# Latent and differential heads: products with the values one slot behind the turning of the probabilities, and the keys' latent root behind the first queries

### What is the reference?

```python
def dense_attention(q, k, v, scale):
    B, S, H, dq = q.shape
    dv = v.shape[-1]
    nq = S // Q_BLOCK
    kf = k.astype(jnp.float32).transpose(0, 2, 1, 3)
    vf = v.astype(jnp.float32).transpose(0, 2, 1, 3)
    qb = q.astype(jnp.float32).transpose(0, 2, 1, 3).reshape(B, H, nq, Q_BLOCK, dq).transpose(2, 0, 1, 3, 4)

    def block(qi):
        s = jnp.einsum("bhqd,bhkd->bhqk", qi, kf) * scale
        return jnp.einsum("bhqk,bhkd->bhqd", jax.nn.softmax(s, axis=-1), vf)

    o = lax.map(block, qb)
    return o.transpose(1, 0, 3, 2, 4).reshape(B, S, H * dv)

def diff_attention(q, k, v, lam):
    B, S, H, _, dh = q.shape
    dv = v.shape[-1]
    nq = S // Q_BLOCK
    kf = k.astype(jnp.float32).transpose(0, 2, 3, 1, 4)
    vf = v.astype(jnp.float32).transpose(0, 2, 1, 3)
    qb = q.astype(jnp.float32).transpose(0, 2, 3, 1, 4).reshape(B, H, 2, nq, Q_BLOCK, dh).transpose(3, 0, 1, 2, 4, 5)

    def block(qi):
        s = jnp.einsum("bhcqd,bhckd->bhcqk", qi, kf) * (dh ** -0.5)
        a = jax.nn.softmax(s, axis=-1)
        return jnp.einsum("bhqk,bhkd->bhqd", a[:, :, 0] - lam * a[:, :, 1], vf)

    o = lax.map(block, qb)
    return o.transpose(1, 0, 3, 2, 4).reshape(B, S, H, dv)

def mixer_ab(x, cos_a, sin_a, cos_b, sin_b, w_in, q_norm, w_q_up, kv_norm, w_kv_up, w_out):
    B, S, _ = x.shape
    h = x @ w_in
    o1 = A_WIDTH
    o2 = 2 * A_WIDTH
    o3 = 3 * A_WIDTH
    o4 = o3 + B_Q_LORA
    o5 = o4 + B_KV_LORA
    shape_a = (B, S, A_HEADS, A_HEAD_DIM)
    qa = apply_rope(h[..., :o1].reshape(shape_a), cos_a, sin_a, A_ROT)
    ka = apply_rope(h[..., o1:o2].reshape(shape_a), cos_a, sin_a, A_ROT)
    va = h[..., o2:o3].reshape(shape_a)
    out_a = dilated_mixture(qa, ka, va).astype(x.dtype)
    cq = rms_norm(h[..., o3:o4], q_norm, RMS_EPS)
    qb = (cq @ w_q_up).reshape(B, S, B_HEADS, B_NOPE + B_ROPE)
    q_pe = apply_rope(qb[..., B_NOPE:], cos_b, sin_b, B_ROPE)
    qb = jnp.concatenate([qb[..., :B_NOPE], q_pe], axis=-1)
    ckv = rms_norm(h[..., o4:o5], kv_norm, RMS_EPS)
    kv = (ckv @ w_kv_up).reshape(B, S, B_HEADS, B_NOPE + B_V)
    k_pe = apply_rope(h[..., o5:].reshape(B, S, 1, B_ROPE), cos_b, sin_b, B_ROPE)
    kb = jnp.concatenate([kv[..., :B_NOPE], jnp.broadcast_to(k_pe, (B, S, B_HEADS, B_ROPE))], axis=-1)
    vb = kv[..., B_NOPE:]
    out_b = dense_attention(qb, kb, vb, (B_NOPE + B_ROPE) ** -0.5).astype(x.dtype)
    return jnp.concatenate([out_a, out_b], axis=-1) @ w_out

...
def mixer_c(x, cos_c, sin_c, w_qkv, lam_params, subln, w_out, lambda_init):
    ...
    o = diff_attention(q, k, v, lam)
    o = rms_norm(o, subln, LN_EPS) * (1.0 - lambda_init)
    return o.reshape(B, S, C_MIX).astype(x.dtype) @ w_out
```

### What does the change do?

For latent and differential heads the four turnings of a head stay in their slot and its four products with the values move to the next slot, where `in_turn` orders them with the turnings of the next head: product, product, turning, product, turning, product, turning, turning. There is one slot more in both loops, and the projections of the output that fill the last slots are divided over it. The values of a head are turned later (latent: a slot later; differential: 18 weight tiles later). Mixture heads keep turnings and products in one slot, and their stream starts at 0.12 of the slot, not 0.05. `norm_latents` becomes `first_latent`: gains and squares of the keys' latent come first, then the split of the queries' latent and the root of its mean square, then the rotated key and the split of the keys' latent; the root of the keys' mean square is taken after the three weight tiles of the first queries.

```diff
--- before.py
+++ after.py
@@ -367,9 +367,9 @@
         p.free[src] = (("swapped", *key), ("rot_cos", *key))
         p.split(dst_op, dst_i, dst_home, s1, (("rot_add", *key),), dst_free)
 
-    def head_values(key, src, src_after, parts, free):
-
-        b, before = p.bank(0, 2, ("v_lo", *key, len(parts) - 1))
+    def head_values(key, src, src_after, parts, free, first_bank=(0, 2)):
+
+        b, before = p.bank(*first_bank, ("v_lo", *key, len(parts) - 1))
         p.add("head_values", *key, bank=b, buf=src, before=src_after, before_bank=before, arg=parts,
               before_tmp=sum((p.take(("vv", k), *free(k)) for k, _ in parts), ()))
         p.free[src] = p.free.get(src, ()) + (("v_turned", *key),)
@@ -675,23 +675,30 @@
         waiting()
         yield
 
-    def times_values(unit, units, probs, vv, first, last, room, bank_free):
-
-        moved = []
-        for ct in range(8):
-            if ct < 4:
-                key = (unit, ct)
-                b, before = p.bank(5, 7, ("lo", "pt", key))
-                p.add("turn", unit, ct, n=ct, bank=b, buf=tuple(probs), before_bank=before, before=units)
-                dst = room[ct]
-                p.split("pt", key, dst, ("bank", b), (("turned", unit, ct),), (("pv", unit, ct),), lo="dve")
-                moved.append(dst)
-            else:
-                c = ct - 4
-                before = p.this_bank(7, *bank_free) if c == 0 and first else ()
-                p.add("pv", unit, c, n=c, buf=moved[c], tmp=vv, before_bank=before, first=first and c == 0,
-                      last=last and c == 3)
+    def turn_probs(unit, units, probs, room):
+
+        for ct in range(4):
+            b, before = p.bank(5, 7, ("lo", "pt", (unit, ct)))
+            p.add("turn", unit, ct, n=ct, bank=b, buf=tuple(probs), before_bank=before, before=units)
+            p.split("pt", (unit, ct), room[ct], ("bank", b), (("turned", unit, ct),), (("pv", unit, ct),), lo="dve")
             yield
+
+    def times_values(unit, vv, first, last, room, bank_free):
+
+        for c in range(4):
+            before = p.this_bank(7, *bank_free) if c == 0 and first else ()
+            p.add("pv", unit, c, n=c, buf=room[c], tmp=vv, before_bank=before, first=first and c == 0, last=last and c == 3)
+            yield
+
+    def in_turn(pvs, turns):
+
+        for stream in (pvs, pvs, turns, pvs, turns, pvs, turns, turns):
+            if stream is not None:
+                next(stream, None)
+                yield
+        for stream in (pvs, turns):
+            if stream is not None:
+                yield from stream
 
     def qkv_of(prefix, n, op, src, dst, dst_free, values, s0, s1):
         banks = {}
@@ -727,9 +734,14 @@
 
         return (("lo", "ab_att", i // 2),)
 
+    def mixture_room(i):
+        return [*pt, h[7] if i < 8 else a[6]]
+
+    def mixture_turns(i):
+        return turn_probs(i, (("probs", i, 3),), t[4 * (i % 2):4 * (i % 2) + 4], mixture_room(i))
+
     def mixture_values(i):
-        yield from times_values(i, (("probs", i, 3),), t[4 * (i % 2):4 * (i % 2) + 4], i % 2, i % 2 == 0, i % 2 == 1,
-                                [*pt, h[7] if i < 8 else a[6]], out_free(i))
+        yield from times_values(i, i % 2, i % 2 == 0, i % 2 == 1, mixture_room(i), out_free(i))
         if i % 2:
             p.split("ab_att", i // 2, h[i // 2], ("bank", 7), (("pv", i, 3),), (("tile", "ab_w_out", 7),), lo="dve")
 
@@ -753,26 +765,28 @@
 
     lat_free = lambda i: (("tile", "ab_q_up", 7),) if i < QL else (("tile", "ab_kv_up", 7),)
 
-    def norm_latents():
+    def first_latent():
+
+
         kpe = QL + KVL
-        p.add("rotate_kpe", buf=m[kpe], tmp=m[6], before=(("latent", kpe),), before_tmp=p.take(m[6], ("kpe_rot",)))
+        for i in range(QL, QL + KVL):
+            gain_latent(kv_mom, i, ("kv_norm", i - QL))
         for i in range(QL):
             p.split("lat", i, a[i], m[i], (("gain_latent", i),), lat_free(i), lo="pool" if i % 2 else "dve")
         yield
+        q_mom.root(p.bank(0, 2, ("rstd", "q_lat")), 1.0 / Q_LORA, RMS_EPS, frees=(("q_up_in", 7),), over=B_DIM, step=m[6])
+        yield
+        p.add("rotate_kpe", buf=m[kpe], tmp=m[6], before=(("latent", kpe),), before_tmp=p.take(m[6], ("kpe_rot",)))
         for i in range(QL, QL + KVL):
-            gain_latent(kv_mom, i, ("kv_norm", i - QL))
             p.split("lat", i, a[i], m[i], (("gain_latent", i),), lat_free(i), lo="pool" if i % 2 else "dve")
-            yield
         p.split("lat", kpe, a[kpe], m[kpe], (("kpe_rot",),), (("kpe_copied", 1, 1),), lo="dve", rows=slice(B_NOPE, B_DIM))
         p.free[m[kpe]] = (("hi", "lat", kpe), ("lo", "lat", kpe))
         yield
-        yield
-        q_mom.root(p.bank(0, 2, ("rstd", "q_lat")), 1.0 / Q_LORA, RMS_EPS, frees=(("q_up_in", 7),), over=B_DIM, step=m[6])
+        p.add("root_table", before=(("rstd", "q_lat"), ("kpe_rot",)))
+        head = qkv_latent(0)
+        yield from some_of(head, QL)
         kv_mom.root(p.bank(0, 2, ("rstd", "kv_lat")), 1.0 / KV_LORA, RMS_EPS, frees=(("kv_up_in", 7),), step=m[6])
-        yield
-        yield
-        p.add("root_table", before=(("rstd", "q_lat"), ("kpe_rot",)))
-        yield
+        yield from head
 
     def qkv_latent(hh):
 
@@ -807,7 +821,7 @@
         return jobs, p.products(jobs, op, ALL_K, src)
 
     ahead_1, ahead_2 = 2, 3
-    for slot in range(n_ab + 3):
+    for slot in range(n_ab + 4):
         part, steps = None, 1
         if slot < n_a:
             if slot % 2 == 0:
@@ -822,38 +836,43 @@
         elif slot < n_a + 1 + B_HEADS:
             part, steps = qkv_latent(slot - n_a - 1), 2 * head_steps
             if slot == n_a + 1:
-                part, steps = chained(norm_latents(), part), 3 * head_steps + 1
+                part, steps = first_latent(), 2 * head_steps + 4
         elif slot == n_a + 1 + B_HEADS:
             p.flush()
             load_p(1, m[0:2])
             jobs_1, steps_1 = outputs_ahead("ab_w_out", "ab_att", h, "mix0", 0, ahead_1, 0, 2)
             part, steps = some_of(steps_1, KT), KT
-        else:
+        elif slot == n_ab + 2:
             split_p(1, m[0:2])
             p.add("load_lambda", buf=m[6], before=p.take(m[6], ("lam_prod",)))
             jobs_2, steps_2 = outputs_ahead("ab_w_out", "ab_att", h, "mix0", ahead_1, ahead_1 + ahead_2, 2, 5)
-            part = chained(some_of(steps_1, (KT - 1) * ahead_1 - KT), some_of(steps_2, (KT - 1) * ahead_2))
-            steps = (KT - 1) * (ahead_1 + ahead_2) - KT
-        soft, vals = slot - 2, slot - 3
+            part, steps = chained(some_of(steps_1, (KT - 1) * ahead_1 - KT), some_of(steps_2, 2 * ahead_2)), 12
+        else:
+            part, steps = some_of(steps_2, (KT - 3) * ahead_2), (KT - 3) * ahead_2
+        soft, turns, vals = slot - 2, slot - 3, slot - 4
         softmax = None if not 0 <= soft < n_ab else mixture_softmax(soft) if soft < n_a else latent_softmax(soft - n_a)
-        values = None if not 0 <= vals < n_ab else mixture_values(vals)
-        weave((part, steps), (softmax, 4), (values, 12 if slot == n_ab + 2 else 8, 0.05))
+        if 0 <= turns < n_a:
+            values = chained(mixture_turns(turns), mixture_values(turns))
+        else:
+            values = in_turn(mixture_values(vals) if n_a <= vals < n_ab else None, mixture_turns(turns) if 0 <= turns < n_ab else None)
+        weave((part, steps), (softmax, 4), (values, 8, 0.12 if turns < n_a else 0.05))
 
         def values_of(i):
             return (("pv", i, 3),)
 
-        if slot % 2 == 1 and slot < n_a:
-            p.later(2, lambda u=slot // 2: head_values(("ab", 2 * u), m[6 + u % 2], (("turn_in", "ab_", u, "v"),), [(0, slice(0, HD))],
-                                                       lambda k: values_of(2 * u)))
-        if slot % 2 == 0 and 2 <= slot < n_a:
-            p.later(2, lambda u=slot // 2 - 1: head_values(("ab", 2 * u + 1), m[6 + u % 2], (("turn_in", "ab_", u, "v"),), [(1, slice(HD, P))],
-                                                           lambda k: values_of(2 * u + 1)))
+        def values_ab(i):
+            u = i // 2
+            head_values(("ab", i), m[6 + u % 2], (("turn_in", "ab_", u, "v"),), [(i % 2, slice(0, HD) if i % 2 == 0 else slice(HD, P))],
+                        lambda k: values_of(i))
+
+        if 1 <= slot < n_a:
+            p.later(2, lambda i=slot - 1: values_ab(i))
         if slot == n_a:
-            head_values(("ab", 7), m[7], (("turn_in", "ab_", 3, "v"),), [(1, slice(HD, P))], lambda k: values_of(7))
-        if n_a < slot <= n_a + B_HEADS:
-            j = slot - n_a - 1
-            p.later(1, lambda j=j: head_values(("ab", 8 + j), m[2 + j % 2], (("kv_up_in", j),), [(j % 2, slice(HD, P))],
-                                               lambda k: values_of(8 + j)))
+            values_ab(7)
+        if n_a + 2 <= slot < n_ab + 2:
+            j = slot - n_a - 2
```

(33 more changed lines are left out.)

### What does the profiler show before the change?

The page is one execution under the profiler, slowest core; times in us unless marked ns, Lnnn a source line. Parts: engine busy times, 40 slices in busy tenths (PEclk is TensorE's granted clock), DMA queues, the critical chain, the costliest instruction groups (busy, mean ns, idle before and its releaser), DMA issues.

```text
span 2549.2 us, 27261 instructions
## 1 busy us (share of the span) xinstructions
PE 2379.3 (93%) x10316; PEld 1870.9 (73%) x10316; DVE 1121.4 (44%) x1890; ACT 1057.8 (41%) x1687; POOL 1108.5 (43%) x551
## 2 busy tenths in 40 slices
PE   5889998999999998997789999999899999999998
PEld 3657776888888885665667888887666667888886
DVE  3667376332231234555665323125466655222235
ACT  4444266433332343444444423234355554323234
POOL 5332355555444455232234434444544444444452
PEclk8999998999999999998999999999999999999999
DMA  3111222333233232111011323332211112333231
GB/s 133 42 33 50 83 75 72 102 99 108 92 95 107 94 96 75 34 46 42 25 36 60 112 90 107 99 100 76 75 56 51 50 58 83 104 95 99 91 101 65
DMA packets 56721, 198.29 MB, mean 78 GB/s; under 512 B 6416, under 2 KB 6928, under 8 KB 56592
## 3 DMA queue, kind: packets, MB, share of 16 engines
q1 hardware_dynamic: 55296, 194.28, 24.5%
q10 hardware_dynamic: 1296, 2.27, 0.2%
HBM read 194.43 MB, written 2.10 MB: 77 GB/s over the span
## 4 chain that ended last, share of the span: by engine, by line
PE 63%; DVE 19%; ACT 11%; issue 3%; POOL 3%; DMA 0%; DVEq 0%; ACTq 0%; POOLq 0%
PE bank L1189 20%; PE bank L1191 20%; PE bank L1190 20%; DVE stats_sb L1712 2%; ACT w_hi L1332 2%; POOL w_lo L1847 2%; PE bank L1195 2%; DVE t_tiles L1721 1%; DVE pt_lo L1535 1%; DVE t_tiles L1701 1%; ACT t_tiles L1382 1%; ACT pt_hi L1357 1%; PE bank L1233 1%; ACT x_resid L1481 1%; DVE x_resid L1771 1%
## 5 line engine op out<-in xcount | busy, mean ns | idle before, releaser
L1847 POOL TENSOR_TENSOR w_lo<-w_raw,w_hi 128x1024 fp32r<-128x1024 f32 x359 | 863.6, 2409 | 1086.4 <-ACT w_hi L1332 1049.8
L1189 PE MATMUL bank<-a_hi,w_hi 128*128 128x512 f32 x1512 | 619.3, 410 | 29.9 <-POOL a_lo L1875 12.5
L1191 PE MATMUL bank<-a_hi,w_lo 128*128 128x512 f32 x1512 | 598.2, 396 | 0.0
L1190 PE MATMUL bank<-a_lo,w_hi 128*128 128x512 f32 x1512 | 598.1, 396 | 0.0
L1189 PE MATMUL bank<-h_hi,w_hi 128*128 128x512 f32 x1296 | 517.7, 399 | 14.8 <-ACT w_hi L1332 5.4
L1191 PE MATMUL bank<-h_hi,w_lo 128*128 128x512 f32 x1296 | 506.5, 391 | 0.0
L1190 PE MATMUL bank<-h_lo,w_hi 128*128 128x512 f32 x1296 | 506.4, 391 | 0.0
L1332 ACT ACTIVATE w_hi<-w_raw 128x1024 fp32r<-128x1024 f32 x339 | 354.9, 1050 | 325.4 <-PE bank L1191 304.4
L1189 PEld LDWEIGHTS bank<-a_hi,w_hi 128*128 128x128 f32 x1512 | 289.8, 192 | 107.3 <-issue 36.6
L1191 PEld LDWEIGHTS bank<-a_hi,w_lo 128*128 128x128 f32 x1512 | 288.9, 191 | 62.4
L1190 PEld LDWEIGHTS bank<-a_lo,w_hi 128*128 128x128 f32 x1512 | 289.9, 192 | 59.7 <-issue 4.4
(11 more groups left out here) (291 smaller groups left out, 2697.1 us busy)
## 6 DMA issues: line engine op xcount, KB each, us to landing
w_raw<-in_weights SPq DMA_DIRECT2D x359, 512.0 KB, 3.5
x_resid<-in_x ACTq DMA_DIRECT2D x8, 256.0 KB, 9.5
out<-x_resid SPq DMA_DIRECT2D x8, 256.0 KB, 2.0
m_tiles<-in_p SPq DMA_DIRECT2D x6, 256.0 KB, 3.8
mats<-in_mats SPq DMA_DIRECT2D x1, 320.0 KB, 8.4
cos_sb<-in_rope SPq DMA_DIRECT2D x1, 256.0 KB, 9.1
sin_sb<-in_rope SPq DMA_DIRECT2D x1, 256.0 KB, 10.0
t_tiles<-in_positions SPq DMA_DIRECT2D x1, 256.0 KB, 3.8
```

The lines of the kernel that those rows point to most:

```text
L1189: pe.matmul(out, w_parts[0], x_parts[0], start=start, stop=False)
L1190: pe.matmul(out, w_parts[0], x_parts[1], start=False, stop=False)
L1191: return pe.matmul(out, w_parts[1], x_parts[0], start=False, stop=stop)
L1847: pool.tensor_tensor(lo, raw[:, x % RAW_SLOTS, :], f32(hi), ALU.subtract).then_inc(*up("w_rest", "w_lo", x))
```

### How long did it take before?

| | |
|---|---|
| time, median of 3 | 2550.27 us (2546.57 to 2551.68) |
| profiled execution, its own time | 2550.54 us |
| its span | 2549.2 us |
| TensorE (PE) busy | 2379.3 us (93%) |
| VectorE (DVE) busy | 1121.4 us (44%) |
| ScalarE (ACT) busy | 1057.8 us (41%) |
| GpSimd (POOL) busy | 1108.5 us (43%) |
| chain that ended last | PE 63%, DVE 19%, ACT 11%, issue 3%, POOL 3% |

### What did the forecast say?

TensorE was taken as the fullest engine, busy 107.12 of 133 us in the latent heads yet idling in waits. Shorter waits and a higher clock made 33 us, less 8 and 1: 24 us less, 2526 us, range 2512 to 2543.

### Did it help?

Change in run time: +0.51%.

The changed kernel takes 2564.74 us, median of 4 (2561.24 to 2566.38), against 2550.58 us (2546.57 to 2551.68) for the kernel before. The ratio is 1.0051, 95% interval 1.0033 to 1.0069: slower, where 24 us less were forecast.

A forecast was written before the change was run, and what follows sets the result against it.

The forecast's parts named there:

- the last product's wait for its turned tile: Latent heads: a slot between turning and product takes off 10 of 11.4 us, in six waits for the tile's low part.
- the cover for the wait for scaled probabilities: Six matmuls ahead of the first turning take off 6 of 8.7 us in latent heads, 7 of 9.8 in differential heads.
- the change adds no work: Whole change: no work is added; a slot is put between turning and product.
- 8 us for VectorE: Taken back because VectorE, busy 90.89 of 133 us with a serial softmax chain, ends part of the removed waits.
- 1 us for the end of the differential heads: Taken back for the shorter fill behind the last differential head: 1 us.
- the worst case: VectorE and ScalarE pace a slot, waits change name, later values' turning and shortened drain add 5 us: about 2555; slower 0.07.
- the keys' root behind the first queries: Ahead of the latent heads: 5 of the 8.7 us go where the sum for a root waits for the keys' squares.
- fewer pauses raise the clock: Latent heads: TensorE's granted clock rises from 0.90 towards 0.95 over 107 us busy, about 5 us.

### Why was the prediction wrong?

24 us less were forecast and 14.3 us more were measured. The outcome is a sum of three parts. Each row of the table is a kernel that was timed, with one part more than the row above it, so a share holds on top of the rows above:

| part | time with it | its share |
|---|---|---|
| kernel before (in the rounds of these runs) | 2550.4 us | |
| the mixture heads' stream starts at 0.12 of its slot | 2529.4 us | -21.0 us |
| products a slot behind in the latent heads, new order of the latents | 2543.3 us | +14.0 us |
| products a slot behind in the differential heads, values turned later | 2564.7 us | +21.4 us |

**The main cause of the slowdown is the differential part.** There the values of a head are turned one weight tile behind the rotation of the keys, in the same pair of banks, of which the product in progress holds one. TensorE waits 3.3 us seven times, 23.2 us in all, until VectorE has read the rotated keys. With the turned values in another pair of banks, the order on TensorE unchanged, the kernel took 2554.8 us, 9.9 us less: that much of the 21.4 us is shown to hang on the shared bank. The remaining 11.5 us aren't settled. In that kernel TensorE is no later than in the kernel before when it rotates the last head's keys, and 11.4 us longer behind that point, some 4.4 us of them (an estimate from 19 matmuls) work moved there. Two pauses of 2.45 and 2.92 us lie in that end. The first is on the square of a head's output, which by the list a flush of the pending steps puts right behind it; the other is on the last head's low part. The kernel before has 1.13 us of the first kind and none of the second. Taking the extra slot away gave nothing (2557.1 us), since the second pause grew to 4.41 us. Turning the values three tiles later in the old banks made the changed kernel 11.2 us slower (2575.9 us), since the next head's first tile then waited 2.68 to 3.65 us. Two rivals weren't run: the start of the differential stream at 0.03 of its slot, not 0, and the products a slot behind with the end of the loop left as it was and without a new wait there.

The steps of the prediction, one by one:

- It put a slot between the turning of a head's probabilities and its products, and took 10 of 11.4 us off for the last product's wait for its turned tile. This is right: that wait is gone from the latent heads. So is the cover for the wait for scaled probabilities, which went from 8.7 to 1.6 us there, and from 9.8 us to nothing in the differential heads.
- It said that the change adds no work, and priced the waits that would come up at 8 us for VectorE and 1 us for the end of the differential heads, with some 5 us more in the worst case. **This is the step that failed.** Work that is moved still needs its banks and its place in the list. Three kinds of wait that it didn't price, or priced too low, measured 40.9 us: the turned values on the keys' bank (23.2 us), the first product of a pair on bank 7 (11.2 us, in three waits), and a weight tile on the bank of the latent heads' turned values (6.5 us). Of these its worst case names the later turning of the values, with some 5 us, about a fifth of what that brought. In the latent heads the waits on bank 7 were the largest part: with the split that empties the bank listed right behind the last product the kernel took 2555.8 us, 8.9 us less.
- It took off 5 of 8.7 us for the keys' root behind the first queries. The sum for the root no longer waits for the squares, but the gain is 1.0 us: the keys' first weight tile now waits 7.7 us for the bank that VectorE empties when it multiplies the first queries by their root (`m_tiles`). VectorE is busy 18.0 of the 20 us from 1160 to 1180 us.
- It let fewer pauses raise the clock, for about 5 us. The latent stretch has 17 waits for 19, but they make 37.3 us for 34.9. The granted clock there stayed at 0.90, and that of the differential stretch fell from 0.98 to 0.95, which makes 11.3 us of longer matmuls. The Trainium skill, "TensorE: Matmul & The Clock Gate" ("What's actually happening"), has only two levels, 1.2 and 2.4 GHz. The traces agree: matmuls of 128x512 take 0.39 us or 0.63 us, so a mean of 0.95 is a full clock with short stretches at half of it. Most of those lie behind pauses: behind six of the seven of 3.3 us matmuls took 0.63 us. With the values turned late alone, the clock held behind five of six pauses of about 2 us.
- The largest effect that a single number made wasn't in the sum at all. The diff starts the mixture heads' stream at 0.12 of a slot, not at 0.05. That alone makes the kernel 21.0 us faster (2529.4 us). Some 6 us of it are the waits of the mixture heads for scaled probabilities (4.13, 2.10 and 2.09 us became one of 2.14 us), 10.1 us are the same matmuls at a higher clock, and 4 us are shorter waits in the latent heads behind. The prediction read the waits only from 1160 us on, and so never saw the stretch that this line acts on. Without it the forecast would have missed by more: the two parts that it did price measured 35.4 us slower.

### What carries over to other kernels?

When a step is moved in a static list, price three things at its new place: which buffer or bank it takes and who frees it last, how far back in that engine's own list the freeing stands, and what was listed behind the old place (here a split that a generator yields only when it is asked once more). A wait that goes away isn't a gain until it is known which wait takes its place: the same 16 tiles' delay of the values cost nothing in the kernel before, where its 15.2 us of waits replaced 15.1 us of others, and stood with 23.2 us of waits in the changed kernel. Read every line of a diff against the stretch it acts on; a changed constant can be worth more than the restructuring beside it.

### What did the runs show of the hardware?

A short VectorE operation can grow many times over beside a GpSimd one. In the differential heads of the kernel after:

```profile
L1748 DVE TENSOR_TENSOR stats_sb<-stats_sb,small x31: 159/160/1030, 1840.7 to 2067.0; 128x1 f32<-128x1 f32 x31
...
L1745 DVE TENSOR_SCALAR t_tiles<-t_tiles,stats_sb x31: 485/490/1578, 1839.5 to 2066.4; 128x512 f32<-128x512 f32 x31
```

The columns are the shortest, the median and the longest in ns. An operation on 128x1 that takes 160 ns as a rule took 1030 ns at 1906.89 us, while GpSimd multiplied the keys by the cosines (1906.46 us, for 1.44 us), and both ended together, at 1907.9 us. The multiplication by a column before it took 1.44 us, not 0.49 us, and ended at 1906.78 us, 0.3 us behind GpSimd's split of the weights (from 1904.12 us, for 2.38 us). These two make 0.87 and 0.95 us more, 1.8 of the 4.3 us from the start of the rotation to the reading of the rotated keys. The Trainium skill, "SBUF — State Buffer" ("SBUF: two separate sides"), says that the two engines share one pair of ports, and that a GpSimd instruction and a VectorE one in a mode with two ports, or with two inputs from SBUF beside a GpSimd one that reads SBUF, lock each other out: whichever starts first has the pair for its whole instruction. The common end at 1907.9 us agrees with it, and the end 0.3 us behind roughly. No run here took GpSimd's work away to test it.
